# Weight sums of the paired second feed-forward product made on GpSimd in place of VectorE

## Chip, cores, metric

One core of a Trainium2 chip. The metric is the device time of one execution in microseconds (us), the median of the runs shown.

## What is computed

A two-layer trunk over 528 tokens (16 meta tokens and 512 frames) of width 1024, all in float32. Layer 0 mixes with a causal convolution and trailing pools, layer 1 with chunked gated linear attention. Each layer ends in a squared-ReLU feed-forward part, and the change lies there:

```python
def squared_relu_mlp(u, w1, w2):
    a = jax.nn.relu(u @ w1)
    return (a * a) @ w2
...
        u = rms_norm(h, ffn_norm_g[i])
        h = h + squared_relu_mlp(u, ffn_w1[i], ffn_w2[i])
```

`w1` is 1024 x 4096 and `w2` 4096 x 1024.

## The kernel before

**Exact products.** TensorE (PE) multiplies in the fp32r format. Each float32 operand is therefore split into a high part, rounded by a copy on ScalarE (ACT), and a low part, the difference, made on VectorE (DVE). A product is three matmuls per tile (`exact`, L1719): high by low, high by high, low by high. Weights are split this way while the kernel runs: SP loads 1 MB blocks into two `raw` buffers, ACT writes `w_hi` (`split_hi`, L493), DVE writes `w_lo` (`split_lo`, L500).

**Feed-forward blocks.** The 4096 hidden columns are taken in four blocks of 1024. The last block of a layer runs plainly. The first three (`paired_ffn`, on PE L1893, ACT L861, DVE L1386) run so:

- Eight *units* i = 0 to 7: PE makes hidden tile i, DVE evacuates it through relu (`relu_out`, L1382), ACT squares it. For each two tiles, DVE makes the partial sums T1 to T4 of the activation halves (L1414, L1419, L1421, L1424), ACT rounds them into `c_hi` (L889), DVE writes `c_lo` (L1401).
- Four *pairs* p = 0 to 3, each two output tiles of the second product by a Strassen-Winograd scheme: seven half-size products of 12 matmuls (`product`, L1909) in place of eight. The products need seven weight units of a `raw` block with sub-blocks A11, A12, A21, A22: these four, less A21, and four sums, S1 = A21 + A22, S3 = A11 - A21, S2 = S1 - A11, S4 = A12 - S2. `pair_sums` (L541) writes the four sums, 128 x 512 each, into the single buffer `s_sum`.

The seven units are split in four *groups*, g0 (A11, A12), g1 (S1, S2), g2 (S3, S4), g3 (A22), by ACT in `pair_hi` (L531) and DVE in `pair_lo` (L539). Group g1 waits for the third sum that is written, g2 for the fourth. g0 of pair p + 1 may overwrite the units of pair p once product 4 of pair p is done, g1 once product 3, g2 once product 6, g3 once product 7. PE waits for g1 before product 2, for g2 before product 5, for g3 before product 7. The third product uses T2, the fourth O1, the fifth T3.

**Order on the engines.** It is written out by hand, each engine's program in its own block, with counting semaphores. On DVE the sums of pair 0 stand in unit 4 and those of pair p + 1 at the start of pair p's products (L1450), ahead of the addition of the copied halves (L1452), the splits g0 to g3 of pair p + 1 and the two evacuations `add_pair` (L1445). A sum of pair p + 1 may overwrite `s_sum` when group g2 of pair p has been split by DVE (`w_lo_ready`, L550). The load of a `raw` block waits until the block two before is split (L578). GpSimd (POOL) sets constants at the start (L657 to L672) and then has nothing to do.

Of the kernel before, what the change touches and what calls it, by code (L numbers as in the profile page):

```python
# [17 lines left out]
ALU = mybir.AluOpType  # L18
# [8 lines left out]
KD = D // P  # L27
# [52 lines left out]
PAIRED = FBLK - 1  # L80
# [12 lines left out]
GROUPS = [0]  # L93
# [100 lines left out]
def raw_count(b):  # L194

    return 16 * (b // 2 + 1 + min(b // 2 + 1, B_POOL // 2))


def build_trunk(nc, x, meta_tokens, mix_norm_g, ffn_norm_g, ffn_w1, ffn_w2, cp_w_in, cp_conv_w,
                cp_conv_b, cp_ln_g, cp_ln_b, cp_pool_w, cp_pool_scale, cp_w_out, gla_w_in,  # L200
                gla_gate_w2, gla_gate_b, gla_head_g, gla_w_out, final_norm_g, out):
    with ExitStack() as ctx:
# [3 lines left out]
        def sem(name):  # L206
            return ctx.enter_context(nc.semaphore(name))
# [131 lines left out]
        raw_loaded = [sem(f"raw_loaded{i}") for i in range(2)]  # L339
# [5 lines left out]
        w_lo_ready = sem("w_lo_ready")  # L345
# [28 lines left out]
        s_ready = sem("s_ready")  # L374
# [85 lines left out]
        def pair_number(layer, fb, p):  # L460
            return 4 * (PAIRED * layer + fb) + p

        def pair_slot(layer, fb, p):
            return SLOT["ffn", layer, fb, KD + 2 * p]

        def pair_raw(layer, fb, p):
            return (B_F1 if layer else B_F0) + 8 * fb + 4 + p
# [40 lines left out]
        def blocks_of(b, m, k, count=1):  # L508

            v = raw[:, b % 2, :].rearrange("p (j q n) -> p q j n", q=2, n=2 * P)  # L510
            return v[:, k:k + count, :, P * m:P * (m + 1)]
# [28 lines left out]

        def pair_sums(layer, fb, p):  # L541

            dve = nc.vector
            b = pair_raw(layer, fb, p)
            n = 4 * pair_number(layer, fb, p)
            a11, a12, a21, a22 = (blocks_of(b, m, k) for m in range(2) for k in range(2))
            s1, s2, s3, s4 = (s_sum[:, i:i + 1, :, :] for i in range(4))
            dve.wait_ge(raw_loaded[b % 2], raw_count(b))
            if p:
                dve.wait_ge(w_lo_ready, GROUPS[b - 1] + 3)  # L550
            elif fb:
                dve.wait_ge(w_lo_ready, GROUPS[b - 5] + 3)
            dve.tensor_tensor(s1, a21, a22, ALU.add).then_inc(s_ready, 1)
            dve.tensor_tensor(s3, a11, a21, ALU.subtract).then_inc(s_ready, 1)
            dve.wait_ge(s_ready, n + 1)
            dve.tensor_tensor(s2, s1, a11, ALU.subtract).then_inc(s_ready, 1)
            dve.wait_ge(s_ready, n + 3)
            dve.tensor_tensor(s4, a12, s2, ALU.subtract).then_inc(s_ready, 1)

        def pair_parts(layer, fb, p):  # L560

# [92 lines left out]
        @block.gpsimd  # L654
        def _(pool):

            pool.memset(ident[:, :], 0.0).then_inc(consts, 1)  # L657
            pool.wait_ge(consts, 1)
            pool.affine_select(out=ident[:, :], in_=ident[:, :], compare_op=ALU.not_equal, fill=1.0,
                               base=0, pattern=[[-1, P]], channel_multiplier=1).then_inc(consts, 1)  # L660
            pool.memset(ones_d[:, :], 1.0 / D).then_inc(consts, 1)
            pool.memset(ones_c[:, :], 1.0 / CONV).then_inc(consts, 1)
            pool.memset(ones_v[:, :], 1.0 / HV).then_inc(consts, 1)
            pool.memset(ones_1[:, :], 1.0).then_inc(consts, 1)
            pool.memset(eps[:, :], EPS).then_inc(consts, 1)
            pool.memset(conv_in[:, :, 0:TAPS - 1], 0.0).then_inc(consts, 1)
            pool.memset(win[:, :, 0:WMAX], 0.0).then_inc(consts, 1)
            pool.memset(rw_both[:, :, :].bitcast(F32), 0.0).then_inc(consts, 1)
            pool.memset(gw2[:, :], 0.0).then_inc(consts, 1)
            for t in range(WMAX - 1):  # L670
                last = pool.memset(rcount[:, t:t + 1], 1.0 / (t + 1))
            last.then_inc(consts, 3)  # L672

        @block.scalar
        def _(act):
# [459 lines left out]
        def _(dve):  # L1135
# [39 lines left out]
            def recip(n, tokens):  # L1175

                evacuated(dve, n)
                V.reciprocal(rstd[:, tokens[0]:tokens[1]], std[:, tokens[0]:tokens[1]])\
                 .then_inc(rstd_ready, 1)
                uses[0] += 1  # L1180
                dve.wait_ge(rstd_ready, uses[0])
# [16 lines left out]
            for i in range(TT + 1):  # L1198
# [6 lines left out]
                if i == 1:  # L1205
                    n = SLOT["xm",]
# [10 lines left out]
            for k in range(KD):  # L1217
                n = SLOT["x", k // 2]
# [47 lines left out]
            for c in range(CT):  # L1266
                n = SLOT["glu", 2 * c + 1]
# [14 lines left out]
            for g in range(PG):  # L1282

                n = SLOT["p", g]
# [23 lines left out]
            for g in range(PG):  # L1308
                n = SLOT["mix", g]
# [25 lines left out]
            n = SLOT["mean",]  # L1335
# [50 lines left out]
            def paired_ffn(layer, fb, tokens):  # L1386

                a, b = tokens
                w = (b - a) // 2
                block = 2 * (B_F1 if layer else B_F0) + 16 * fb  # L1390
                for i in range(KD):
                    if fb == 0 and i == 0:
                        recip(SLOT["stat", 2 * layer + 1], tokens)
                    j = i // 2
                    count = 4 * (PAIRED * layer + fb) + j
                    t = KD * FBLK * layer + KD * fb + i
                    now = parts8[:, j % 2, :, 0:w]

                    def part_lo(first, last, n):
                        dve.wait_ge(part_hi_ready, 4 * count + n)  # L1400
                        V.tensor_tensor(c_lo[:, first:last + 1, j, 0:w], now[:, first:last + 1, :],  # L1401
                                        c_hi[:, first:last + 1, j, 0:w].bitcast(F32), ALU.subtract)\
                         .then_inc(part_lo_ready, 1)

                    relu_out(layer, fb, i, tokens)
                    if i == KD // 2:
                        pair_sums(layer, fb, 0)
                    if i < KD // 2:
                        split_lo(block + i + 4)
                    elif i < KD - 1:  # L1410
                        pair_lo(layer, fb, 0, i - KD // 2)
                    if i % 2 == 0:
                        dve.wait_ge(sq_ready, t + 1)
                        V.tensor_tensor(now[:, T1, :], now[:, E2, :], now[:, E1, :], ALU.subtract)\  # L1414
                         .then_inc(t_ready, 1)
                        part_lo(E1, T1, 1)
                    else:
                        dve.wait_ge(sq_ready, t + 1)
                        V.tensor_tensor(now[:, T2, :], now[:, O2, :], now[:, T1, :], ALU.subtract)\  # L1419
                         .then_inc(t_ready, 1)  # L1420
                        V.tensor_tensor(now[:, T3, :], now[:, O2, :], now[:, E2, :], ALU.subtract)  # L1421
                        part_lo(T2, T2, 2)
                        dve.wait_ge(t_ready, 3 * count + 2)
                        V.tensor_tensor(now[:, T4, :], now[:, O1, :], now[:, T2, :], ALU.subtract)\  # L1424
                         .then_inc(t_ready, 1)
                        part_lo(O1, O2, 3)
                        part_lo(T3, T4, 4)
                        if i == KD - 1:
                            pair_lo(layer, fb, 0, i - KD // 2)
                for p in range(KD // 2):  # L1430
                    q = pair_number(layer, fb, p)
                    n = pair_slot(layer, fb, p)
                    kept = act2[:, p % 2, 0:2 * w].rearrange("p (t n) -> p t n", t=2)
                    late = h[:, 2 * p:2 * p + 2, a + w:b]

                    def next_lo(g):
                        if p < KD // 2 - 1:
                            pair_lo(layer, fb, p + 1, g)
                        else:
                            split_lo(block + 16 + g)  # L1440

                    def add_pair(m):

                        filled(dve, n + m)
                        V.tensor_tensor(h[:, 2 * p + m, a:b], h[:, 2 * p + m, a:b],  # L1445
                                        ps[:, (n + m) % NS, BANK - w:BANK + w], ALU.add)\
                         .then_inc(evac[(n + m) % NS], 1)

                    if p < KD // 2 - 1:
                        pair_sums(layer, fb, p + 1)  # L1450
                    dve.wait_ge(copied, 2 * q + 2)
                    V.tensor_tensor(late, late, kept, ALU.add).then_inc(late_added, 1)  # L1452
                    next_lo(0)
                    next_lo(1)
                    dve.wait_ge(late_added, q + 1)
                    add_pair(0)
                    next_lo(2)
                    add_pair(1)
                    next_lo(3)
# [50 lines left out]
            for hd in range(HEADS):  # L1510
                n = SLOT["gate", hd]
# [28 lines left out]
            for hd in range(HEADS):  # L1540
                n = SLOT["k", hd]
# [29 lines left out]
            for hd in range(HEADS):  # L1571
                n = SLOT["q", hd]
# [601 lines left out]
```

## Time and profile before

| | |
|---|---|
| median of 3 runs | 1142.8 us (1142.53 to 1143.88) |
| the profiled execution, its own time | 1144.11 us |
| its span | 1142.3 us |
| mean granted TensorE clock | 0.995 of full speed |
| busy, share of the span | PE 98%, DVE 66%, ACT 46%, POOL 0% |
| weight sums on DVE | 96 instructions |

The span runs from the first to the last instruction; 1.8 us of the profiled execution's own time lie around it. A start time in a timeline counts from the start of the span.

### The profile page before, as it was taken

How to read it: one execution, taken by the hardware profiler on the slowest of the kernel's cores; microseconds unless marked ns; L12 is line 12 of the kernel's file. 1: busy time of each engine (PE TensorE's matmuls, PEld its weight loads, DVE VectorE, ACT ScalarE, POOL GpSimd, SP SyncE). 2: the span in 40 equal slices, each digit the busy share in tenths (PEclk: the TensorE clock that was granted, in tenths of full speed). 3: DMA queues.
4: the chain of work that ended last, by engine and by line, in shares of the span. 5: the costliest groups of instructions: out<-in, count | busy, mean ns of one | idle time of the engine just before them, and what ended most of it. 6: DMA issues, size and time to landing. Idle time of an engine off the chain costs nothing.

```text
span 1142.3 us, 18589 instructions
## 1 busy us (share of the span) xinstructions
PE 1120.3 (98%) x7767; PEld 1042.9 (91%) x7767; DVE 757.6 (66%) x1069; ACT 526.5 (46%) x827; POOL 2.9 (0%) x30
## 2 busy tenths in 40 slices
PE   6999999999999999999999999999999999999997
PEld 6999999999999999999899888787899898898886
DVE  5898888786786785454453344655886786785443
ACT  7436556454454454333353133543554554454332
POOL 1000000000000000000000000000000000000000
PEclk9999999999999999999899999999999999999999
DMA  7322023134134224232123211132224234233311
GB/s 204 112 75 74 1 75 97 52 111 123 63 95 128 75 76 146 75 111 75 37 78 108 74 49 63 38 111 74 74 83 140 74 93 130 73 109 113 111 38 75
DMA packets 98864, 100.32 MB, mean 88 GB/s; under 512 B 2802, under 2 KB 95660, under 8 KB 98780
## 3 DMA queue, kind: packets, MB, share of 16 engines
q1 hardware_dynamic: 98716, 99.05, 27.7%
q8 instruction: 62, 1.02, 0.4%
q14 instruction: 22, 0.18, 0.0%
q10 hardware_dynamic: 64, 0.07, 0.0%
HBM read 97.02 MB, written 2.10 MB: 87 GB/s over the span
## 4 chain that ended last, share of the span: by engine, by line
PE 95%; DVE 2%; DMA 1%; ACT 1%; issue 0%; SPq 0%; ACTq 0%; DVEq 0%
PE ps L1732 61%; PE ps L1918 21%; PE ps L1999 4%; PE ps L1847 3%; PE ps L2041 2%; PE ps L2056 1%; PE ps L1779 1%; PE ps L1740 1%; DMA raw<-in_cp_w_in_dram 1%; PE ps L1991 1%; DVE w_lo L500 0%; DVE conv L1263 0%; ACT w_hi L493 0%; PE ps L2076 0%; PE ps L2067 0%
## 5 line engine op out<-in xcount | busy, mean ns | idle before, releaser
L1732 PE MATMUL ps<-u_lo,w_hi 128*128 128x272 f32 (+1 forms) x1120 | 299.2, 323 | 2.5 <-DVE u_lo L1220 2.5
L1732 PE MATMUL ps<-u_hi,w_lo 128*128 128x272 f32 (+1 forms) x1120 | 295.6, 320 | 0.0
L1732 PE MATMUL ps<-u_hi,w_hi 128*128 128x272 f32 (+1 forms) x1120 | 295.6, 319 | 0.0
L500 DVE TENSOR_TENSOR w_lo<-raw,w_hi 128x1024 fp32r<-128x1024 f32 x132 | 161.1, 1223 | 100.4 <-ACT w_hi L493 100.4
L493 ACT ACTIVATE w_hi<-raw 128x1024 fp32r<-128x1024 f32 x132 | 138.7, 1055 | 192.8 <-PE ps L1732 181.0
L1732 PEld LDWEIGHTS ps<-u_lo,w_hi 128*128 128x128 f32 x1120 | 183.8, 188 | 20.6 <-issue 5.6
L1732 PEld LDWEIGHTS ps<-u_hi,w_hi 128*128 128x128 f32 x1120 | 185.0, 189 | 16.4 <-issue 1.2
L1732 PEld LDWEIGHTS ps<-u_hi,w_lo 128*128 128x128 f32 x1120 | 183.6, 188 | 15.4
L1918 PE MATMUL ps<-c_lo,w_hi 128*128 128x264 f32 (+1 forms) x672 | 190.0, 283 | 0.0
L1918 PE MATMUL ps<-c_hi,w_hi 128*128 128x264 f32 (+1 forms) x672 | 189.8, 283 | 0.0
L1918 PE MATMUL ps<-c_hi,w_lo 128*128 128x264 f32 (+1 forms) x672 | 189.8, 282 | 0.0
L1918 PEld LDWEIGHTS ps<-c_hi,w_hi 128*128 128x128 f32 x672 | 126.6, 188 | 0.1
L1918 PEld LDWEIGHTS ps<-c_lo,w_hi 128*128 128x128 f32 x672 | 126.4, 188 | 0.1
L1918 PEld LDWEIGHTS ps<-c_hi,w_lo 128*128 128x128 f32 x672 | 126.5, 188 | 0.0
L1382 DVE SCALAR_TENSOR_TENSOR relu<-ps,rstd 128x528 f32<-128x528 f32 (+1 forms) x64 | 44.7, 699 | 62.3 <-PE ps L1732 62.2
L889 ACT ACTIVATE c_hi<-parts 128x528 fp32r<-128x528 f32 (+1 forms) x96 | 54.1, 581 | 67.0 <-DVE parts L1414 38.4
L1732 PE MATMUL ps<-a_lo,w_hi 128*128 128x272 f32 (+2 forms) x336 | 81.1, 303 | 0.0
L1732 PE MATMUL ps<-a_hi,w_hi 128*128 128x272 f32 (+2 forms) x336 | 80.1, 300 | 0.0
L1732 PE MATMUL ps<-a_hi,w_lo 128*128 128x272 f32 (+2 forms) x336 | 80.0, 300 | 0.0
L1401 DVE TENSOR_TENSOR c_lo<-parts,c_hi 128x528 fp32r<-128x528 f32 (+1 forms) x96 | 60.3, 631 | 22.6 <-ACT c_hi L889 17.5
L539 DVE TENSOR_TENSOR w_lo<-s_sum,w_hi 128x1024 fp32r<-128x1024 f32 x48 | 58.7, 1222 | 10.0 <-ACT w_hi L531 9.5
L1263 DVE SCALAR_TENSOR_TENSOR conv<-conv_in,cw,conv 128x528 f32<-128x528 f32 x79 | 57.5, 764 | 1.1
(245 smaller groups left out, 1523.1 us busy)
## 6 DMA issues: line engine op xcount, KB each, us to landing
raw<-in_ffn_w_dram SPq DMA_DIRECT2D x64, 1024.0 KB, 5.4
raw<-in_gla_w_in_dram SPq DMA_DIRECT2D x12, 1024.0 KB, 5.4
raw<-in_cp_w_in_dram SPq DMA_DIRECT2D x8, 512.0 KB, 5.2
raw<-in_cp_w_out_dram SPq DMA_DIRECT2D x4, 1024.0 KB, 5.1
raw<-in_gla_w_out_dram SPq DMA_DIRECT2D x4, 1024.0 KB, 5.1
xin<-in_x_dram SPq DMA_DIRECT2D x4, 512.0 KB, 5.7
raw<-in_cp_w_in_dram SPq DMA_DIRECT2D x2, 1024.0 KB, 5.0
out_dram<-y_tok SPq DMA_DIRECT2D x4, 512.0 KB, 3.4
```

The lines of the kernel that those rows point to most:

```text
L493: act.activation(w_view(w_hi, n), half_view(raw, n), ACT.Copy).then_inc(w_hi_ready, 1)
L500: dve.tensor_tensor(w_view(w_lo, n), half_view(raw, n), w_view(w_hi, n).bitcast(F32), ALU.subtract).then_inc(w_lo_ready, 1)
L539: dve.tensor_tensor(lo, src, hi.bitcast(F32), ALU.subtract).then_inc(w_lo_ready, 1)
L889: act.activation(c_hi[:, first:last + 1, j, 0:w], now[:, first:last + 1, :], ACT.Copy)\
L1263: V.scalar_tensor_tensor(out=conv[:, c, :], in0=src, scalar=wt, in1=conv[:, c, :], op0=ALU.mult, op1=ALU.add).then_inc(tap_done[c], 1)
L1382: V.scalar_tensor_tensor(out=relu[:, i % 2, a:b], in0=slot_ap(n, tokens), scalar=0.0, in1=rstd[:, a:b], op0=ALU.max, op1=ALU.mult)\
L1401: V.tensor_tensor(c_lo[:, first:last + 1, j, 0:w], now[:, first:last + 1, :], c_hi[:, first:last + 1, j, 0:w].bitcast(F32), ALU.subtract)\
L1732: last = mm(ps[:, n % NS, c:c + b - a], l, r[:, a - origin:b - origin], start=(k == 0 and i == 0), stop=(k == count - 1 and i == 2))
L1847: last = mm(ps[:, n % NS, col:col + b - a], l, r[:, a:b], start=(i == mine[0] and m == 0), stop=(i == mine[-1] and m == 2))
L1918: last = mm(bank, l[:, 0, j, :], r, start=(fresh and j == 0 and m == 0), stop=(j == KD // 2 - 1 and m == 2), skip_group_check=not fresh)
L1999: last = mm(ps[:, n % NS, 0:256], l, r[:, k, :], start=(k == 0 and i == 0), stop=(k == KD - 1 and i == 2))
L2041: last = mm(ps[:, n % NS, HV * hd:HV * (hd + 1)], kc[:, HK * hd:HK * (hd + 1)], vc[:, HV * hd:HV * (hd + 1)], start=True, stop=True)
```

## The change

`pair_sums` issues its four additions from GpSimd in place of VectorE, with the same operands, the same waits and the same semaphore steps. Its calls are taken out of DVE's program; GpSimd's program makes all 24 of them in order after its constants.

```diff
         def pair_sums(layer, fb, p):
 
-            dve = nc.vector
+            pool = nc.gpsimd
...
-            dve.wait_ge(raw_loaded[b % 2], raw_count(b))
+            pool.wait_ge(raw_loaded[b % 2], raw_count(b))
             if p:
-                dve.wait_ge(w_lo_ready, GROUPS[b - 1] + 3)
+                pool.wait_ge(w_lo_ready, GROUPS[b - 1] + 3)
             elif fb:
-                dve.wait_ge(w_lo_ready, GROUPS[b - 5] + 3)
...
+                pool.wait_ge(w_lo_ready, GROUPS[b - 5] + 3)
+            pool.tensor_tensor(s1, a21, a22, ALU.add).then_inc(s_ready, 1)
+            pool.tensor_tensor(s3, a11, a21, ALU.subtract).then_inc(s_ready, 1)
+            pool.wait_ge(s_ready, n + 1)
+            pool.tensor_tensor(s2, s1, a11, ALU.subtract).then_inc(s_ready, 1)
+            pool.wait_ge(s_ready, n + 3)
+            pool.tensor_tensor(s4, a12, s2, ALU.subtract).then_inc(s_ready, 1)
...
             last.then_inc(consts, 3)
+            for layer in range(2):
+                for fb in range(PAIRED):
+                    for p in range(KD // 2):
+                        pair_sums(layer, fb, p)
...
                     relu_out(layer, fb, i, tokens)
-                    if i == KD // 2:
-                        pair_sums(layer, fb, 0)
                     if i < KD // 2:
...
-                    if p < KD // 2 - 1:
-                        pair_sums(layer, fb, p + 1)
                     dve.wait_ge(copied, 2 * q + 2)
```

On DVE, from unit 7 of a block into the products of pair 0, this stood before (`parts` are the activation sums; the row of `c_lo` that stands alone is T2's):

```order
L1382 SCALAR_TENSOR_TENSOR relu<-ps,rstd 128x528 [waits sq_ready,filled]
L1419 TENSOR_TENSOR parts<-parts 128x264 [waits sq_ready]
L1421 TENSOR_TENSOR parts<-parts 128x264
L1401 TENSOR_TENSOR c_lo<-parts,c_hi 128x264 [waits part_hi_ready]
L1424 TENSOR_TENSOR parts<-parts 128x264 [waits t_ready]
L1401 TENSOR_TENSOR c_lo<-parts,c_hi 128x2x264 [waits part_hi_ready] x2
L539 TENSOR_TENSOR w_lo<-raw,w_hi 128x512 [waits w_hi_ready,filled]
L553 TENSOR_TENSOR s_sum<-raw 128x512 [waits w_lo_ready,raw_loaded1]
L554 TENSOR_TENSOR s_sum<-raw 128x512
L556 TENSOR_TENSOR s_sum<-s_sum,raw 128x512 [waits s_ready]
L558 TENSOR_TENSOR s_sum<-raw,s_sum 128x512 [waits s_ready]
L1452 TENSOR_TENSOR h<-h,act 128x2x264 [waits copied]
```

And now, with the rows ahead of them from unit 6:

```order
L539 TENSOR_TENSOR w_lo<-s_sum,w_hi 128x1024 [waits w_hi_ready,filled]
L1416 TENSOR_TENSOR parts<-parts 128x264 [waits sq_ready]
L1405 TENSOR_TENSOR c_lo<-parts,c_hi 128x2x264 [waits part_hi_ready]
L1386 SCALAR_TENSOR_TENSOR relu<-ps,rstd 128x528 [waits sq_ready,filled]
L1421 TENSOR_TENSOR parts<-parts 128x264 [waits sq_ready]
L1423 TENSOR_TENSOR parts<-parts 128x264
L1405 TENSOR_TENSOR c_lo<-parts,c_hi 128x264 [waits part_hi_ready]
L1426 TENSOR_TENSOR parts<-parts 128x264 [waits t_ready]
L1405 TENSOR_TENSOR c_lo<-parts,c_hi 128x2x264 [waits part_hi_ready] x2
L539 TENSOR_TENSOR w_lo<-raw,w_hi 128x512 [waits w_hi_ready,filled]
L1452 TENSOR_TENSOR h<-h,act 128x2x264 [waits copied]
```

The four `s_sum` rows have left DVE's program, and the addition into `h` follows the split at once. On GpSimd the sums now stand after the constants, pair after pair; these are the first two pairs:

```order
L671 MEMSET rcount 128x1 x15
L553 TENSOR_TENSOR s_sum<-raw 128x512 [waits raw_loaded0]
L554 TENSOR_TENSOR s_sum<-raw 128x512
L556 TENSOR_TENSOR s_sum<-s_sum,raw 128x512 [waits s_ready]
L558 TENSOR_TENSOR s_sum<-raw,s_sum 128x512 [waits s_ready]
L553 TENSOR_TENSOR s_sum<-raw 128x512 [waits w_lo_ready,raw_loaded1]
L554 TENSOR_TENSOR s_sum<-raw 128x512
L556 TENSOR_TENSOR s_sum<-s_sum,raw 128x512 [waits s_ready]
L558 TENSOR_TENSOR s_sum<-raw,s_sum 128x512 [waits s_ready]
```

Nothing stands between two pairs there, so a pair's sums are held back by their two waits alone, the loaded block and the split of the pair before, and no longer by DVE's place in its program. The programs of PE and SP are the same in both kernels, and ACT's has the same instructions in the same order.

## Rows read from the trace of the kernel before

**Rows 1.** The page, busy time of each engine, share of the span, instructions
```profile
PE 1120.3 (98%) x7767; PEld 1042.9 (91%) x7767; DVE 757.6 (66%) x1069; ACT 526.5 (46%) x827; POOL 2.9 (0%) x30
```

**Rows 2.** The waits of PE: line, releaser, total us, times, longest us
```profile
PE ps L1779 <- DMA gain_rows<-in_mix_norm_g_dram: 5.8, 1, 5.8
```

**Rows 3.** The chain that ended last, in order of time: start us, us, what
```profile
187.06 41.07 PE ps L1732 x336
228.12 40.90 PE ps L1918 x336
...
1000.81 39.80 PE ps L1918 x336
```

**Rows 4.** Two product phases in windows: us, then busy us of each engine
```profile
1000.65:1010.55 9.90, 9.90 (x85) 9.89 (x84) 8.76 (x15) 7.03 (x12) 0.00 (x0) 1.00 0.33 107
1010.60:1020.54 9.94, 9.94 (x86) 9.94 (x85) 9.15 (x13) 5.23 (x8) 0.00 (x0) 1.00 0.34 108
```

**Rows 5.** `s_sum` by tile: duration ns min/median/max, first and last start us
```profile
L553 DVE TENSOR_TENSOR s_sum<-raw x24: 681/684/692, 211.2 to 1023.4; 128x512 f32<-128x512 f32 x24
```

**Rows 6.** Timeline of DVE, layer 1, around the third pair
```profile
1019.36 1.23 DVE L539 TENSOR_TENSOR w_lo<-s_sum,w_hi 128x1024 fp32r<-128x1024 f32 x1 [0.40 <-ACT w_hi L531]
...
1021.10 1.22 DVE L539 TENSOR_TENSOR w_lo<-s_sum,w_hi 128x1024 fp32r<-128x1024 f32 x1
...
1022.83 0.69 DVE L539 TENSOR_TENSOR w_lo<-raw,w_hi 128x512 fp32r<-128x512 f32 x1
1023.43 0.69 DVE L553 TENSOR_TENSOR s_sum<-raw 128x512 f32<-128x512 f32 x1
...
1025.97 0.68 DVE L1452 TENSOR_TENSOR h<-h,act 128x512 f32<-128x512 f32 x1
```

**Rows 7.** GpSimd's groups, shapes apart: busy us, mean ns of one
```profile
L668 POOL MEMSET rw_both<- 128x512 f32 x1 | 0.5, 524 | 0.0
...
L659 POOL TENSOR_SCALAR_AFFINE_SELECT ident<-ident 128x128 f32<-128x128 f32 x1 | 0.3, 293 | 0.2 <-POOL ident L657 0.2
...
L661 POOL MEMSET ones_d<- 128x128 f32 x1 | 0.2, 204 | 0.0
```

**Rows 8.** The page, DMA issues: KB each, median us from issue to landing
```profile
raw<-in_ffn_w_dram SPq DMA_DIRECT2D x64, 1024.0 KB, 5.4
```

**Rows 9.** Timeline of DVE, layer 1, units 6 and 7 of the third block: start us, us
```profile
996.47 1.23 DVE L539 TENSOR_TENSOR w_lo<-s_sum,w_hi 128x1024 fp32r<-128x1024 f32 x1 [0.53 <-ACT w_hi L531]
997.61 0.42 DVE L1414 TENSOR_TENSOR parts<-parts 128x256 f32<-128x256 f32 x1
998.73 0.69 DVE L1401 TENSOR_TENSOR c_lo<-parts,c_hi 128x512 fp32r<-128x512 f32 x1 [0.70 <-ACT c_hi L889]
...
1002.24 0.42 DVE L1419 TENSOR_TENSOR parts<-parts 128x256 f32<-128x256 f32 x1 [0.70 <-ACT parts L898]
...
1003.15 0.43 DVE L1401 TENSOR_TENSOR c_lo<-parts,c_hi 128x256 fp32r<-128x256 f32 x1
```

**Rows 10.** Timeline of PE: the first product matmul of that stage
```profile
1000.65 0.28 PE L1918 MATMUL ps<-c_lo,w_hi 128*128 128x256 f32 x1
```

**Rows 11.** Timeline of DVE, layer 0, the same place
```profile
223.52 1.23 DVE L539 TENSOR_TENSOR w_lo<-s_sum,w_hi 128x1024 fp32r<-128x1024 f32 x1 [0.52 <-ACT w_hi L531]
224.66 0.43 DVE L1414 TENSOR_TENSOR parts<-parts 128x264 f32<-128x264 f32 x1
...
229.58 0.43 DVE L1419 TENSOR_TENSOR parts<-parts 128x264 f32<-128x264 f32 x1 [0.71 <-ACT parts L898]
...
230.51 0.43 DVE L1401 TENSOR_TENSOR c_lo<-parts,c_hi 128x264 fp32r<-128x264 f32 x1
```

**Rows 12.** Timeline of PE, layer 0: the first product matmul
```profile
227.96 0.29 PE L1918 MATMUL ps<-c_lo,w_hi 128*128 128x264 f32 x1
```

**Rows 13.** Timeline of ACT: the next pair's two splits that read the sums
```profile
1028.14 1.05 ACT L531 ACTIVATE w_hi<-s_sum 128x1024 fp32r<-128x1024 f32 x1
1029.35 1.07 ACT L531 ACTIVATE w_hi<-s_sum 128x1024 fp32r<-128x1024 f32 x1 [0.15 <-PE ps L1918]
```

More of the change, by code:

```diff
@@ L547, in pair_sums @@
             s1, s2, s3, s4 = (s_sum[:, i:i + 1, :, :] for i in range(4))
-            dve.wait_ge(raw_loaded[b % 2], raw_count(b))
+            pool.wait_ge(raw_loaded[b % 2], raw_count(b))
             if p:
-                dve.wait_ge(w_lo_ready, GROUPS[b - 1] + 3)
+                pool.wait_ge(w_lo_ready, GROUPS[b - 1] + 3)
             elif fb:
-                dve.wait_ge(w_lo_ready, GROUPS[b - 5] + 3)
[L553 to L558, printed above, removed]
+                pool.wait_ge(w_lo_ready, GROUPS[b - 5] + 3)
[5 more added lines that the diff above has]
+            pool.tensor_tensor(s4, a12, s2, ALU.subtract).then_inc(s_ready, 1)
         def pair_parts(layer, fb, p):
```

## The prediction

> **What bounds the kernel now.** I read the page first, then the waits of PE, then the chain that ended last, and the stages around the change last. PE is busy for 1120.3 of 1142.3 us [rows 1], so only 22 us are not matmul time, and its longest wait, 5.8 us, is at the very start, for a small load [rows 2]. The chain names the paired stages as single unbroken pieces of PE: the units of layer 0's first block, then 40.90 us for its four pairs (336 matmuls, 121.7 ns each), and 39.80 us for the four pairs of a block of layer 1 (118.5 ns each) [rows 3]. There are six such product stages. In two product phases PE is busy for the whole window, and DVE for 8.76 of 9.90 and 9.15 of 9.94 us, while GpSimd does nothing [rows 4]. So DVE is nearly full there but never late. Work taken off DVE frees time for which PE does not wait: **the change can gain nothing in these stages**, and it can lose whatever the new place makes late. About 0.2% (2.3 us) is what a measurement of this kernel can tell from no change.
>
> **What leaves DVE.** 96 sums of some 684 ns [rows 5]. Back to back the four of a pair hold DVE for 1025.97 - 1023.43 = 2.54 us [rows 6], 24 x 2.54 = 61 us in all. Worth 0 us for the end: PE hides them. If PE did wait for DVE somewhere this would be a gain; no such wait stands in these stages.
>
> **What GpSimd now pays for a sum.** The trace has no addition there. A memset of 512 elements takes 524 ns and one of 128 takes 204, so 0.83 ns an element and 97 ns fixed; an instruction of 128 elements that reads and writes takes 293, 89 ns more than the memset [rows 7]. Lower bound: 0.52 us, the write alone. Upper bound: two inputs, each as dear as that whole instruction scaled by four, 2 x 1.17 = 2.3 us. I take the write plus two reads at 89 ns per 128 elements, 0.52 + 2 x 0.36 = 1.2 us, since that instruction is the nearest row; a pair's sums are then 4.8 us, against 2.54 on DVE.
>
> **Where they now stand.** The sums of pair 0 start when their block has landed, in units 2 to 3, and are wanted in unit 5. What they might delay on DVE there (weight halves three units ahead of use, relu of a tile in four PSUM slots) has whole units of 5.6 us to spare: 0 us. The load of a block waits for the last split of the pair two before; if that split comes 0.7 us late the load does too, but it is issued a phase ahead and lands in 5.4 us [rows 8], some 3 us before the sums want it: 0 us. SP's queue holds nothing else. Two places have little room.
>
> *Entry into the products.* The sums of pair 1 may start when g2 of pair 0 is split, in unit 6: at 996.47 + 1.23 = 997.70 us in layer 1 [rows 9]. At 1002.24 DVE begins the chain of T2 (L1419), whose `c_lo` ends at 1003.58. Product 3 wants its last quarter after 33 matmuls, at 1000.65 + 33 x 0.1185 = 1004.56 [rows 10]: 0.98 us of room. Between 997.70 and 1002.24 lie 4.54 us, and the sums need 4.8, so GpSimd is still reading SBUF when that chain starts, and DVE's own instructions of unit 6 (L1414, L1401) lie in the same stretch. In layer 0 the stretch is 229.58 - 224.75 = 4.83 us and the room 227.96 + 33 x 0.1217 - 230.94 = 1.04 us [rows 11, 12].
>
> What an overlap of the two engines costs, no row shows, since GpSimd is idle before. From below: nothing. From above: an instruction of DVE with two SBUF inputs and a sum never run together and each waits for the whole other. By the upper end the sums and L1401 follow L1414: 998.03 + 0.69 + 4.8 = 1003.52, so L1419 is 1.28 us late and PE waits 0.30 us; in layer 0, 224.66 + 0.43 + 0.7 + 4.8 = 230.6, 1.0 us late, 0 us of wait. Each change from one engine to the other also loses the 0.09 us by which DVE's instructions now overlap (the split at 996.47 is 1.23 us long, but the next instruction starts 1.14 after it); four changes make 0.36, so 0.7 and 0.3 us, 0.5 in the mean.
>
> *The phases that follow.* The sums of the next pair start at 1021.10 + 1.22 = 1022.32 [rows 6]. ACT wants three of them at 1028.14 and the fourth at 1029.35 [rows 13], so there are 5.8 us for 3.6 and 7.0 for 4.8; alone they are in time up to 1.75 us a sum. PE wants g1 of pair 2 at 1000.65 + (2 x 84 + 12) x 0.1185 = 1021.98, and it is split at 1020.59, 1.4 us ahead. By the upper end of the overlap's cost each phase holds 4.8 us of sums and, on DVE, three instructions of 1.22, one of 0.69 and one of 0.68 with two SBUF inputs, together 9.83 us of a phase of 9.94 (layer 1) or 10.22 (layer 0), and four to eight changes of 0.09 us on top. That is up to 0.6 us over, plus a sum of 1.2 us that gets ahead of a split on which the next group rests, in each of two phases, against 1.4 us of room: 0 to 2.3 us a block. I take 0.5, near the lower end, since only unlucky orders reach the other.
>
> **Sum.** 0.5 + 0.5 = 1.0 us in each of six blocks, 6 us. Between nothing and full exclusion I have no row to choose by; I take exclusion because the stages have so little to spare that even part of it shows: at the entry the sums already fill the stretch, and 0.4 us a block beyond the room can be told from no change. The profiled execution's 1144.1 us (1142.3 of span and 1.8 around it) would be 1150.1; it lies 1.3 above the median, so the forecast is 1142.8 + 6 = **1148.8 us**. The ends of this case: 0.4 us a block, just what can be told from no change, 1145; and 0.7 + 2.3 = 3.0 a block, 18 us, 1161.
>
> The Trainium skill ("SBUF — State Buffer", Who interferes with whom) states that a DVE instruction with two SBUF inputs contends with a GpSimd instruction that reads SBUF, and that the later one is blocked until the first has finished; by that rule the sum is the 6 us above, without it 0. No row here shows it. The Trainium skill ("GPSIMD Engine Reference", Performance versus the Vector engine) gives 4497 ns for an addition of 2048 elements, an estimate of 1.12 us for one of these; with it the entry chain would be 0.3 us shorter and the sum about 4 us.
>
> **The rivals.**
> - *The overlap costs little or nothing* (not slower). Each engine goes on at its own pace; a sum of 1.2 us stays under the 1.75 us from which ACT would wait, and the entry's 1 us of room swallows small stretching. For it: the windows above, wide but for the entry, and PE without a gap. Against it: at the entry the two engines surely run together. It decides if T2's chain is late by under 1.0 us. Time: 1142.8, within 0.7.
> - *A sum costs much more than 1.2 us.* At 1.6 us with full exclusion the entry is 2.9 us late (1.9 of wait, 2.2 with changes), and a phase holds 6.4 + 5.03 + 0.7 = 12.1 us against 9.94, 2.2 over in two phases less 1.4 of room, 3.0: some 5 us a block, 31 us, 1174. Against it: the memset's pace.
> - *DVE's free time pays somewhere.* Only if a wait of PE that the profile lists ends earlier; none of them is in a paired stage. 1142 or below, by chance of the runs.
>
> **Chances.** Forecast 0.56; no cost 0.34; dear sums 0.06; gain 0.04. Slower by over 0.2%: the forecast, most of the dear sums, 0.60. Within: 0.36. Faster: 0.04. The range takes in no cost and the forecast's own ends but for the last microsecond: 1142.0 to 1160.0; the forecast's own is 1145 to 1161.
>
> **What would show it.** Right: GpSimd busy for about 115 us or more with 96 additions near 1.2 us or longer; DVE busy some 60 us less by its count but with longer instructions or new idle time where they meet the sums; PE's first waits inside the products, on `c_lo` of unit 7 (product 3 of pair 0) and on `w_lo` of g1, some 1 us a block; units and the rest of the kernel unchanged. Wrong: product stages still 40.9 and 39.8 us in one piece (no cost), or waits of ACT on `s_sum` of several us a phase (dear sums). A time below 1140.5 would mean that a stage bounded by DVE was overlooked.

## The result, and the profile after

The changed kernel takes 1148.52 us (median of 4 runs, 1148.18 to 1150.95) against 1142.88 us for the kernel before: **5.6 us slower** by the medians. The ratio estimated from all the runs is 1.0041, with a 95% interval of 1.003 to 1.0053, which is 3.4 to 6.1 us.

The page of the changed kernel: its span, and the busy time of the engines, to be set beside [rows 1].

```profile
span 1146.9 us, 18589 instructions
PE 1121.0 (98%) x7767; PEld 1042.3 (91%) x7767; DVE 746.4 (65%) x973; ACT 526.6 (46%) x827; POOL 146.7 (13%) x126
```

The span has grown by 4.6 us and PE has only 0.7 us more to do, so PE waits more. DVE has lost 96 instructions that took 61 us but is only 11.2 us less busy (757.6 before): its other instructions have grown, for an instruction that is held up by another engine counts as busy (L1421 below, 1.56 us in place of 0.42). GpSimd is busy for 146.7 us. The waits of PE in the changed kernel (line, releaser, total us, times, longest) name the new one:

```profile
PE ps L1918 <- ACT ps L875: 3.7, 5, 0.9
```

These are five waits for a copy by ACT (L875) at the third product, three of 0.6 us in layer 0 and two of 0.9 us in layer 1. The copy is the *seed copy* of pair 0: ACT copies the result of product 1 out of its PSUM bank, and product 3, which adds to that bank, must wait until this is done (`seed`, and PE's wait for `seeded`). The other waits stand as before, within 0.3 us each. The six product stages, measured in the timeline of PE from a stage's first product matmul to the first matmul of the next unit, add up so (us):

| | layer 0 | layer 1 | sum |
|---|---|---|---|
| before | 40.90, 40.90, 40.90 | 39.81, 39.82, 39.80 | 242.13 |
| after | 41.75, 41.75, 41.77 | 40.10, 40.95, 40.95 | 247.27 |

That is 5.14 us more in the stages; the stretch ahead of the first stage and the one between the two layers were 0.3 us shorter each in this execution. So nothing is lost outside the stages. The timelines of GpSimd, DVE and ACT at the entry of the last stage (start us, us) answer to [rows 9, 10]:

```profile
1001.24 1.34 POOL L553 TENSOR_TENSOR s_sum<-raw 128x512 f32<-128x512 f32 x1 [15.79 <-DVE w_lo L539]
1002.55 1.74 POOL L554 TENSOR_TENSOR s_sum<-raw 128x512 f32<-128x512 f32 x1
1004.25 1.29 POOL L556 TENSOR_TENSOR s_sum<-s_sum,raw 128x512 f32<-128x512 f32 x1
1005.62 1.30 POOL L558 TENSOR_TENSOR s_sum<-raw,s_sum 128x512 f32<-128x512 f32 x1
```

```profile
999.87 1.23 DVE L539 TENSOR_TENSOR w_lo<-s_sum,w_hi 128x1024 fp32r<-128x1024 f32 x1 [0.53 <-ACT w_hi L531]
...
1002.13 1.00 DVE L1405 TENSOR_TENSOR c_lo<-parts,c_hi 128x512 fp32r<-128x512 f32 x1 [0.70 <-ACT c_hi L893]
1004.25 0.69 DVE L1386 SCALAR_TENSOR_TENSOR relu<-ps,rstd 128x512 f32<-128x512 f32 x1 [1.11 <-PE ps L1732]
1005.64 1.56 DVE L1421 TENSOR_TENSOR parts<-parts 128x256 f32<-128x256 f32 x1 [0.70 <-ACT parts L902]
...
1007.68 0.42 DVE L1405 TENSOR_TENSOR c_lo<-parts,c_hi 128x256 fp32r<-128x256 f32 x1
```

```profile
1004.98 0.63 ACT L902 ACTIVATE parts<-relu 128x512 f32<-128x512 f32 x1 [2.88 <-DVE relu L1386]
1007.23 0.42 ACT L893 ACTIVATE c_hi<-parts 128x256 fp32r<-128x256 f32 x1 [1.63 <-DVE parts L1421]
1007.56 0.37 ACT L875 ACTIVATE ps<-ps 128x256 f32<-128x256 f32 x1
```

```profile
1006.76 0.28 PE L1918 MATMUL ps<-c_hi,w_lo 128*128 128x256 f32 x1
1007.97 0.38 PE L1918 MATMUL ps<-c_lo,w_hi 128*128 128x256 f32 x1 [0.93 <-ACT ps L875]
```

Sum 4 starts at 1005.62. The first instruction of T2's chain, L1421, starts at 1005.64 and needs 0.42 us, but it ends at 1007.20, 0.28 us after the sum: it is 1.56 us long. ACT rounds T2 at once (L893 at 1007.23) and makes the seed copy behind it, and PE, which had its last matmul at 1006.76, goes on at 1007.97. The chain that ended last runs through just these steps (start us, us, what):

```profile
1005.64 1.57 DVE parts L1421
...
1007.23 0.42 ACT c_hi L893
1007.65 0.28 ACT ps L875
...
1007.97 4.05 PE ps L1918 x32
```

The same shows in unit 6, where sum 2 lasts 1.74 us and DVE's `c_lo` 1.00 in place of 0.69. The relu at 1004.25 reads one operand from PSUM and one from SBUF, and keeps its 0.69 us beside a running sum.

### The profile page after: what moved, and what is told of

It is laid out like the page before. It is cut to its first block, busy times and chain, and to the rows that moved or that the text cites. A ratio compares the mean times of both kernels' runs of the same rounds, so it can differ in the third digit from the quotient of the medians.

```text
span 1146.9 us, 18589 instructions
## 1 busy us (share of the span) xinstructions
PE 1121.0 (98%) x7767; PEld 1042.3 (91%) x7767; DVE 746.4 (65%) x973; ACT 526.6 (46%) x827; POOL 146.7 (13%) x126
## 4 chain that ended last, share of the span: by engine, by line
PE 94%; DVE 3%; ACT 1%; DMA 1%; issue 1%; SPq 0%; ACTq 0%; DVEq 0%
PE ps L1732 61%; PE ps L1918 20%; PE ps L1999 4%; PE ps L1847 3%; PE ps L2041 2%; PE ps L2056 1%; PE ps L1779 1%; PE ps L1740 1%; DMA raw<-in_cp_w_in_dram 1%; PE ps L1991 1%; DVE parts L1421 1%; DVE w_lo L500 0%; DVE conv L1267 0%; DVE relu L1386 0%; ACT parts L902 0%
## 5 line engine op out<-in xcount | busy, mean ns | idle before, releaser
L500 DVE TENSOR_TENSOR w_lo<-raw,w_hi 128x1024 fp32r<-128x1024 f32 x132 | 164.1, 1246 | 100.4 <-ACT w_hi L493 100.4
L553 POOL TENSOR_TENSOR s_sum<-raw 128x512 f32<-128x512 f32 x24 | 32.3, 1345 | 883.8 <-DMA raw<-in_ffn_w_dram 700.0
L893 ACT ACTIVATE c_hi<-parts 128x528 fp32r<-128x528 f32 (+1 forms) x96 | 54.1, 581 | 71.6 <-DVE parts L1421 35.6
L1405 DVE TENSOR_TENSOR c_lo<-parts,c_hi 128x528 fp32r<-128x528 f32 (+1 forms) x96 | 64.8, 678 | 22.4 <-ACT c_hi L893 17.1
L539 DVE TENSOR_TENSOR w_lo<-raw,w_hi 128x1024 fp32r<-128x1024 f32 (+1 forms) x48 | 61.7, 1286 | 16.7 <-ACT w_hi L531 16.3
```

The costliest lines, as they stand in the source:

```text
L500: dve.tensor_tensor(w_view(w_lo, n), half_view(raw, n), w_view(w_hi, n).bitcast(F32), ALU.subtract).then_inc(w_lo_ready, 1)
L539: dve.tensor_tensor(lo, src, hi.bitcast(F32), ALU.subtract).then_inc(w_lo_ready, 1)
L553: pool.tensor_tensor(s1, a21, a22, ALU.add).then_inc(s_ready, 1)
L893: act.activation(c_hi[:, first:last + 1, j, 0:w], now[:, first:last + 1, :], ACT.Copy)\
```

## The experiments

Ratios are to the kernel before, run beside each version on the same chip, with their 95% intervals. In those runs the kernel before took 1144.0 to 1144.2 us in the median (1142.5 to 1145.9), while the times named in the expectations start from 1142.9, so they are compared by their distance from the kernel before. *Stage sum* is the sum of the six product stages as in the table above: 242.13 us before, 247.27 in the changed kernel.

**1. Pair 1 back on DVE.** `pair_sums` takes an engine:

```diff
-                    for p in range(KD // 2):
+                    for p in (0, 2, 3):
                         pair_sums(layer, fb, p)
...
+                    if p == 0:
+                        pair_sums(layer, fb, p + 1, nc.vector)
                     dve.wait_ge(copied, 2 * q + 2)
```

> The changed kernel with the sums of pair 1 back on DVE (where they stood before), those of pairs 0, 2 and 3 on GpSimd. Theory (the loss is at the entry into the products, where the sums of pair 1 meet the chain of T2 on DVE): all of it goes, 1142.9 us within 1, and no wait of PE stands in a product stage although 72 of the 96 sums are still on GpSimd. Rival 1 (the loss is in the phases between pairs, where the two engines share most of the time): it stays above 1146. Rival 2 (any load on GpSimd costs in proportion): three quarters of 5.6 us stay, 1147.

Measured: 1.0004 (0.9995 to 1.0012), stage sum 242.15, no wait of PE in the stages. With three quarters of the sums on GpSimd all of the loss is gone. In the phases that follow, from one pair to the next, the two engines do hold each other up, as GpSimd's timeline shows (1.29 us is a sum left alone):

```profile
1014.62 1.29 POOL L553 TENSOR_TENSOR s_sum<-raw 128x512 f32<-128x512 f32 x1 [31.15 <-DVE w_lo L539]
1015.87 1.74 POOL L554 TENSOR_TENSOR s_sum<-raw 128x512 f32<-128x512 f32 x1
1017.57 1.75 POOL L556 TENSOR_TENSOR s_sum<-s_sum,raw 128x512 f32<-128x512 f32 x1
1019.39 2.17 POOL L558 TENSOR_TENSOR s_sum<-raw,s_sum 128x512 f32<-128x512 f32 x1
```

Four sums take 6.9 us there. ACT waits for the fourth of them seven times, 0.9 us at most and 6.2 us in all, and PE still has no wait. Rivals 1 and 2 fall.

**2. Only pair 1 on GpSimd.** The opposite part of the change:

```diff
-                    for p in range(KD // 2):
-                        pair_sums(layer, fb, p)
+                    pair_sums(layer, fb, 1)
...
+                    if i == KD // 2:
+                        pair_sums(layer, fb, 0, nc.vector)
...
+                    if p in (1, 2):
+                        pair_sums(layer, fb, p + 1, nc.vector)
```

> Only the sums of pair 1 on GpSimd, those of pairs 0, 2 and 3 on DVE as before. Theory (entry): the whole loss with a quarter of the change, 1148.5 within 1, with PE waits of 0.7 to 0.9 us at product 3 of pair 0. Rival 1 (phases): 1143 to 1144. Rival 2 (in proportion): 1144.3.

Measured: 1.0044 (1.0031 to 1.0056), stage sum 247.27, the changed kernel's to the hundredth. A quarter of the moved sums makes all of the loss. This and the run before settle the place.

**3. GpSimd busy but not reading.** Pair 1's sums replaced by memsets of `s_sum`, so this kernel leaves out the true sums of that pair (`again` is a new semaphore, `repeats` its count):

```diff
+            if p == 1:
+                wide = s_sum[:, 0:3, :, :]
+                repeats[0] += 1
+                pool.memset(wide, 0.5).then_inc(again, 1)
+                pool.wait_ge(again, repeats[0])
+                for k in range(3):
+                    if k:
+                        pool.wait_ge(s_ready, n + k)
+                    pool.memset(wide, 0.5).then_inc(s_ready, 1)
+                pool.memset(s_sum[:, 3:4, :, :], 0.5).then_inc(s_ready, 1)
+                return
```

> The changed kernel with GpSimd's four sums of pair 1 replaced by memsets into the sums' buffer, which read nothing: four of 1536 elements (1.4 us each by the memsets' pace) and one of 512, about 6 us in place of 5.7, so they cover the chain of T2 on DVE. The output is not the reference's, since S1 to S4 of pair 1 hold a constant. Theory (DVE and GpSimd exclude each other while both read SBUF with DVE's two inputs): no exclusion with a GpSimd instruction that only writes, so L1421 is 0.42 us again and the time 1142.9 within 1. Rival (any busy GpSimd, its writes or its semaphores hold DVE): L1421 of pair 0's entry stays at 1.3 to 1.6 us and the time at 1148.

Measured: 1.0007 (0.9998 to 1.0016), stage sum 242.18. The timelines of GpSimd and DVE at the last entry (L1434 is T2's first instruction in this file):

```profile
997.24 1.38 POOL L558 MEMSET s_sum<- 128x1536 f32 x1 [15.77 <-DVE w_lo L541]
998.67 4.27 POOL L563 MEMSET s_sum<- 128x1536 f32 x3
1002.88 0.53 POOL L564 MEMSET s_sum<- 128x512 f32 x1
```

```profile
1001.66 0.43 DVE L1434 TENSOR_TENSOR parts<-parts 128x256 f32<-128x256 f32 x1 [0.70 <-ACT parts L915]
1002.00 0.42 DVE L1436 TENSOR_TENSOR parts<-parts 128x256 f32<-128x256 f32 x1
1002.57 0.42 DVE L1418 TENSOR_TENSOR c_lo<-parts,c_hi 128x256 fp32r<-128x256 f32 x1 [0.15 <-ACT c_hi L906]
```

GpSimd writes through the whole chain of T2 and every instruction of that chain on DVE keeps its length. So it is not GpSimd's work, its writes or its semaphores: the exclusion needs its reads. The Trainium skill ("SBUF — State Buffer", Who interferes with whom) has this rule, with the exception for a GpSimd instruction that only writes. The traces agree with both halves: T2's first instruction takes 1.56 us beside a sum that reads and 0.43 beside memsets.

**4. The seed copy first.** In ACT's unit 7 of the changed kernel:

```diff
-                        part_hi(T2, T2, 2)
                         if i == KD - 1:
                             seed(0)
+                        part_hi(T2, T2, 2)
```

> The changed kernel with ACT's seed copy of pair 0 (which product 3 waits for) moved ahead of the rounding of T2 in unit 7. In the changed kernel PE's wait ends with that seed copy, which stands on ACT behind the late T2. Theory (the wait is for the seed because ACT is held by T2, while T2's own use is nine matmuls or 1.1 us later): most of the loss goes, 1144 within 1; T2's sums on DVE are as late as in the changed kernel (instructions of L1421 of 1.3 to 1.6 us), but only 0.1 to 0.2 us of wait a block is left, now on c_lo. Rival (PE needs T2 itself at once, or the splits of the next pair): the time stays at 1148.

Measured: 1.0011 (1.0003 to 1.002), stage sum 243.71: 3.6 of the 5.1 us of the stages are back, and 0.26 us a stage is left where I expected 0.1 to 0.2. The rest is not a wait for `c_lo`, as I had expected. These rows show ACT and PE at the last entry:

```profile
1004.65 0.37 ACT L875 ACTIVATE ps<-ps 128x256 f32<-128x256 f32 x1
...
1007.19 0.63 ACT L893 ACTIVATE c_hi<-parts 128x512 fp32r<-128x512 f32 x1 [1.16 <-DVE parts L1426]
1007.73 0.62 ACT L531 ACTIVATE w_hi<-raw 128x512 fp32r<-128x512 f32 x1
...
1008.51 0.38 ACT L926 ACTIVATE act<-ps 128x256 f32<-128x256 f32 x1
```

```profile
1008.51 0.28 PE L1918 MATMUL ps<-c_hi,w_hi 128*128 128x256 f32 x1
1008.63 0.28 PE L1918 MATMUL ps<-c_hi,w_lo 128*128 128x256 f32 x1
1008.94 0.39 PE L1918 MATMUL ps<-c_lo,w_hi 128*128 128x256 f32 x1
```

The seed copy is in time (1004.65). PE's next gap is 0.31 us from start to start in place of 0.12, at product 5, which needs ACT's copy of product 3's result (L926, 1008.51 + 0.38 = 1008.89); that copy stands in ACT's queue behind the rounding of T3 and T4, which the late chain on DVE delays. One late DVE instruction thus comes back in two places, both by way of ACT's order.

**5. The same move without the change.**

> The kernel before with the same move of the seed copy and nothing else. PE has no wait in these stages, so every theory expects 1142.9 within 1; if it is faster by over 1 us, the move has a gain of its own and the gain of the same move on the changed kernel is no measure of the wait.

Measured: 0.9997 (0.9988 to 1.0007), stage sum 241.91: nothing that the times can tell, and 0.2 us in the stages. So the gain in run 4 is the wait's, not the move's. The 0.2 us fit a seed copy that was only just in time before. ACT and PE at the last entry of the kernel before:

```profile
1003.02 0.37 ACT L871 ACTIVATE ps<-ps 128x256 f32<-128x256 f32 x1
```

```profile
1003.48 0.35 PE L1918 MATMUL ps<-c_lo,w_hi 128*128 128x256 f32 x1
```

The copy ended at 1003.02 + 0.37 = 1003.39, 0.09 us before the first matmul of product 3.

**6. All four sums of pair 1 held back.**

```diff
+            if p == 1:
+                pool.wait_ge(part_lo_ready, 16 * (PAIRED * layer + fb) + 16)
             pool.tensor_tensor(s1, a21, a22, ALU.add).then_inc(s_ready, 1)
```

> The changed kernel, with the sums of pair 1 also held back until DVE has made the last c_lo of the block. Theory (only the meeting with T2's chain costs): the wait at product 3 goes; the three sums that g1 needs are ready about 4.3 us after the hold ends, some 1009.5 in layer 1 by the times of before, where ACT wants them at 1008.3, so g1 of pair 1 is split about 1 us later than it could be, at about 1011.8 to 1012.3 against PE's need at 1012.0: 1143 to 1145. Rival (a late start only moves the loss to g1): 1147 or more, with PE waits on w_lo of L539 at product 2 of pair 1.

A miss: 1.0084 (1.007 to 1.0097), stage sum 250.86, worse than the change. The rival was right. GpSimd and ACT at the last stage:

```profile
1010.88 1.59 POOL L555 TENSOR_TENSOR s_sum<-raw 128x512 f32<-128x512 f32 x1 [23.43 <-DVE c_lo L1407]
1012.43 1.75 POOL L556 TENSOR_TENSOR s_sum<-raw 128x512 f32<-128x512 f32 x1
1014.13 2.28 POOL L558 TENSOR_TENSOR s_sum<-s_sum,raw 128x512 f32<-128x512 f32 x1
```

```profile
1016.44 1.06 ACT L531 ACTIVATE w_hi<-s_sum 128x1024 fp32r<-128x1024 f32 x1 [2.65 <-POOL s_sum L558]
```

T2 is undisturbed (L1423 0.43 us), but the three sums now meet DVE's additions and splits and take 5.5 us (1010.88 to 1016.41), not the 4.3 I had counted from lone sums and a little spare. ACT waits 2.65 us for them, and PE then waits for g1 at product 2 of pair 1 (waits of PE: `w_lo` L539, 6.8 us in 7 times).

**7. The same with the seed copy first.**

> The same hold together with the seed copy ahead of T2's rounding. If the hold has removed the meeting, the move of the seed gives nothing more: the same time as with the hold alone within 1 us. If some T2 is still late, it is faster than the hold alone by over 1 us.

Measured: 1.0079 (1.0065 to 1.0093), stage sum 250.85: no difference, as expected when the meeting with T2 is gone.

**8. The sums of pairs 2 and 3 made twice** (in the kernel of run 1):

```diff
+            if p >= 2:
...
+                for dst, x0, x1, what, after in ops:
+                    if after:
+                        pool.wait_ge(s_ready, after)
+                    pool.tensor_tensor(dst, x0, x1, what).then_inc(again, 1)
+                    repeats[0] += 1
+                    pool.wait_ge(again, repeats[0])
+                    pool.tensor_tensor(dst, x0, x1, what).then_inc(s_ready, 1)
```

> The sums of pair 1 on DVE, and on GpSimd each sum of pairs 2 and 3 made twice, so that one costs about 2.7 us. A test of the room in the phases that I gave as 1.75 us a sum: the three sums that g1 needs now take 8.2 us where there are 5.8 and 1.4 of room. Theory (a loop of split, sums, ACT split, DVE split per pair): each of two phases grows from 9.94 to some 13 us, 3 to 4 us each less 1.4 of room, so 5 to 7 us a block and 30 to 42 us in all: 1173 to 1185, with ACT's g1 waiting for GpSimd. Rival (the phases have much more room than worked out): under 1160.

A miss in size: 1.0565 (1.0551 to 1.058), 1208.45 us, stage sum 306.38, 64 us more where I expected 30 to 42. Windows of 10 us in its last stage (us, PE busy, PEld, DVE, ACT, POOL, then the granted clock):

```profile
1064.00:1074.00 10.00, 10.00 (x87) 10.00 (x86) 6.80 (x7) 3.20 (x6) 7.33 (x5) 1.00 0.33 107
1074.00:1084.00 10.00, 5.61 (x36) 5.21 (x35) 5.00 (x5) 3.21 (x5) 7.12 (x6) 0.80 0.00 0
1084.00:1094.00 10.00, 8.74 (x63) 8.54 (x61) 4.13 (x4) 2.88 (x4) 9.69 (x7) 0.85 0.35 105
```

GpSimd and PE in the same stage:

```profile
1066.52 1.30 POOL L561 TENSOR_TENSOR s_sum<-raw 128x512 f32<-128x512 f32 x1 [31.14 <-DVE w_lo L541]
...
1077.49 2.15 POOL L564 TENSOR_TENSOR s_sum<-raw,s_sum 128x512 f32<-128x512 f32 x1
```

```profile
1081.57 0.58 PE L1933 MATMUL ps<-c_lo,w_hi 128*128 128x256 f32 x1 [1.35 <-ACT ps L888]
1081.95 0.42 PE L1933 MATMUL ps<-c_hi,w_hi 128*128 128x256 f32 x1
1082.16 0.41 PE L1933 MATMUL ps<-c_hi,w_lo 128*128 128x256 f32 x1
```

Two things were left out of the estimate. ACT waited for the fourth sum too, not only the third: the fourth was ready 13.1 us after the sums began (1066.52 to 1079.64). And PE lost time twice. It idled, and then it ran slower: it stood still for 3.0 us before 1078.54, ran twelve matmuls 0.12 us apart (2.4 GHz), stood still for 1.35 us before 1081.57, and the next 24 matmuls were 0.21 us apart, which is the lower of its two levels, 1.2 GHz. The mean granted clock of these two windows is 0.80 and 0.85. The mechanism of the rival "dear sums" is confirmed, the size is not.

**9. Only sum 4 of pair 1 held back**, which follows from the entry's rows:

```diff
             pool.wait_ge(s_ready, n + 3)
+            if p == 1:
+                pool.wait_ge(part_lo_ready, 16 * (PAIRED * layer + fb) + 16)
             pool.tensor_tensor(s4, a12, s2, ALU.subtract).then_inc(s_ready, 1)
```

> The changed kernel with only the fourth sum of pair 1 held back until DVE has made the last c_lo of the block; the first three run in unit 6 as they do in the changed kernel. There the third sum ends at 1005.54 and T2's chain starts on DVE at 1005.64 (layer 1), so it is the fourth sum alone that the chain meets; g2, which wants it, is 4 us later. Theory (the whole loss is the one meeting with sum 4): L1421 is 0.42 us again at the entry, the product stages are back at 40.90 and 39.81 us, 1142.9 to 1143.5 with all 96 sums on GpSimd. Rival (a held fourth sum is late for g2 as all four were when held together, or the third sum now meets the chain): stages of 41.2 us or more, 1145 or more.

Measured: 1.0006 (0.9997 to 1.0015), stage sum 242.16, with all 96 sums on GpSimd. GpSimd and DVE at the last entry:

```profile
1001.90 1.28 POOL L556 TENSOR_TENSOR s_sum<-s_sum,raw 128x512 f32<-128x512 f32 x1
1006.50 1.61 POOL L560 TENSOR_TENSOR s_sum<-raw,s_sum 128x512 f32<-128x512 f32 x1 [3.31 <-DVE c_lo L1407]
```

```profile
1003.29 0.42 DVE L1423 TENSOR_TENSOR parts<-parts 128x256 f32<-128x256 f32 x1 [0.70 <-ACT parts L904]
...
1006.88 1.79 DVE L1454 TENSOR_TENSOR h<-h,act 128x512 f32<-128x512 f32 x1
```

L1423 (T2) has its 0.42 us. Sum 4 now meets the addition L1454 (1.79 us in place of 0.68), and no wait of PE in the stages comes of it.

**10. The same with the seed copy first.**

> The same, with the seed copy also ahead of T2's rounding on ACT. If the held fourth sum leaves no lateness, the move adds nothing: the same time within 1 us. If the third sum still reaches into the chain in some blocks, this version is faster than the last by up to 1 us a block.

Measured: 1.0001 (0.9992 to 1.001), stage sum 241.91. Neither this nor any other version beats the kernel before by more than the times can tell: PE has no wait there to give back.

## Why the prediction was right

Forecast 1148.8 us, measured 1148.5. The exclusion and the place named first, the entry, are right. That the total comes so close is luck: the entry costs more than forecast, the phases cost nothing, and the two errors cancel. The two waits of PE that the prediction named, on `c_lo` and on `w_lo` of g1, do not stand in the list; the wait is for ACT's seed copy.

- **No gain in these stages.** Right. Runs 1, 9 and 10 move 72 or 96 sums off DVE and have the stages of before.
- **A sum on GpSimd costs 1.2 us.** Close: 1.29 alone (the first sum of a pair takes 1.293 us in the median, at most 1.80). The Trainium skill's figure ("GPSIMD Engine Reference", Performance versus the Vector engine) gave an estimate of 1.12, a quarter of its 4497 ns for four times the elements; the measured 1.29 decides. With exclusion the 96 sums took 145.7 us in all, 1.52 each.
- **The upper end for the overlap.** Right, and shown by run 3 to be an exclusion that needs GpSimd's reads. My 0.09 us for each change of engine is not borne out as such: a held instruction of 0.42 us ends 0.28 after the sum that held it, so it loses less than the whole sum.
- **Entry, 0.5 us a block.** The mechanism right, the size short. T2's chain was forecast 1.28 us late in layer 1 and 1.0 in layer 0, and in five of the six blocks it is 1.14 and 0.85 late (L1421 of 1.56 and 1.28 us); the sixth is below. The step that failed is the room: "Product 3 wants its last quarter after 33 matmuls", 0.98 us. Product 3 wants the seed copy at its first matmul, after 24, and ACT's program has that copy behind T2's rounding; the room is 0.1 us (run 5). PE loses just what the chain is late, 1.14 and 0.85 us, and run 4 shows that with the copy in front most of the loss goes. So the entry costs 0.86 us a block in the mean (5.14 / 6), and not 0.5.
- **The phases that follow, 0.5 us a block.** Wrong: nothing (runs 1 and 2). The engines do exclude each other there, but in run 1's rows the three sums that g1 needs take 4.7 us (1014.62 to 1019.32) where 5.8 were free, and what ACT waits for the fourth, 0.9 us at most, lies within the 1.4 us of room. I had put a price on the worst orders, and they did not come.
- **Pair 0's sums cost nothing.** Right: in units 2 and 3 of the first block a sum lengthens a split to 1.54 us and L1421 to 1.52, and no unit grows: the stretches of eight units between two stages last 46.9 us in layer 0 and 44.8 in layer 1 in both kernels.
- **The rivals.** "Costs little" fails at the entry, the place named against it; "dear sums" did not come, and run 8 suggests that they would have cost more than I worked out.

One block shows how narrow this is. In layer 1's first block sum 4 came a moment after L1421 and not before it:

```profile
835.01 1.56 POOL L558 TENSOR_TENSOR s_sum<-raw,s_sum 128x512 f32<-128x512 f32 x1
```

```profile
834.99 0.43 DVE L1421 TENSOR_TENSOR parts<-parts 128x256 f32<-128x256 f32 x1 [0.70 <-ACT parts L902]
835.33 1.52 DVE L1423 TENSOR_TENSOR parts<-parts 128x256 f32<-128x256 f32 x1
```

Here DVE started 0.02 us ahead and got through first; L1423 was held in place of L1421, ACT made the seed copy in time, and that stage lost 0.29 us and not 1.14. In run 2 the same block went the same way with the starts listed 0.01 us the other way round (sum 4 at 836.94, DVE at 836.95), so the listed starts tell the order only to some hundredths of a microsecond.

## What to carry to other kernels

Moving two-input work from DVE to GpSimd relieves DVE only where its own instructions do not read two SBUF operands at that moment; here 61 us moved freed 11. Before such a move, look for the first instruction after which another engine's queue holds something that PE wants at once: room has to be read from the tightest waiter behind that queue, here a copy on ACT that had nothing to do with the late data. And hold back single instructions, not the whole group: holding one sum of four removed the loss, holding all four made it worse.

## What the runs showed that I had not expected

A difference of some hundredths of a microsecond in who comes first was worth 0.85 us of the stage, and it fell the same way in the changed kernel and in run 2, which have the same sums at that place (40.10 and 40.08 us in that stage, 40.95 in the two after it). Run 4, which has them too, also had L1421 undisturbed in that block. In run 8, where PE stood still for 3.0 and then 1.35 us within 6 us, the matmuls after that ran at the lower clock level. So long waits cost more than their length: 43 us of listed waits (31.8 for `w_lo`, 11.2 for the seed copy) became 64 us of longer stages. An estimate from the timeline of PE: about 130 matmuls stood some 0.21 us apart in place of 0.12, which makes 12 of the 21 us between the two; the rest lies in the start-to-start distance around each wait, which is longer than the listed wait.
